# Between the stages of a two-layer decoder step: output stores, ring places of the mixer's weights, and the order of modulation products

## What was changed

It has five parts. The mixer of layer 1 takes places 6 to 10 (those of pair 30) in place of 0 to 4, so its first loads wait for all pairs but the last; the experts of layer 1 then begin in places 0 to 5. The modulation products around norms 1 to 4 are dealt out anew, and the last of five, unit 44, moves from beside the input projection of layer 1 to norm 4. The first expert loads of layer 0 wait for their place's modulation unit one by one. VectorE takes the reciprocal of norm 3 after three gated tiles in place of six, and leaves out two instructions at the end of the expert loop that prepare a further round. The three blocks of the output are each stored by SyncE when they are ready; before, SyncE stored two together and GpSimd the third. `unit_used` starts at 7 in place of 1, and all waits on it are raised by the same 6.

```diff
@@ -57,12 +57,13 @@
 NMOD = 6 * DT
 MOD_AT = [8, 10, 12, 14, 16, 18, 20, 22, 24, 26, 28, 30, 32, 32]
 MOD_MIX = 40
-LATE_AT = [44, 46, 48, 48, 48, 48, 48, 48, 48]
+LATE_AT = [45, 47, 48, 48, 48, 48, 48, 48, 48]
 NPAIR = NE // 2
 EBODY = 4
 NTURN = NPAIR // EBODY
 PU = 6
 RU = NPAIR * PU
+USED0 = PU + 1
 SEL_R = NPAIR + 2
@@ -453,12 +454,16 @@
         N1 = len(mix_units)
         U_SH = (N0 - 3, N1 - 3)
+        def mix_slot(n):
+
+            return n % MSLOTS + (PU if n >= N0 else 0)
+
         def mix_view(n):
-            return ring[:, n % MSLOTS, :].rearrange("p (a n) -> p a n", a=mix_units[n][2])
-
-        def eslot(j):
-
-            return (j + PU) % ESLOTS
+            return ring[:, mix_slot(n), :].rearrange("p (a n) -> p a n", a=mix_units[n][2])
+
+        def eslot(l, j):
+
+            return (j + (0 if l else PU)) % ESLOTS
         block = ctx.enter_context(nc.Block())
@@ -489,9 +494,9 @@
                     sp.wait_ge(S["shd_mm"], 8 * (l + 1))
             def mix_load(n):
-                if n >= MSLOTS:
+                if n >= MSLOTS and not N0 <= n < N0 + MSLOTS:
                     wait_used(n - MSLOTS)
-                sp.dma_start(ring[:, n % MSLOTS, :], mix_units[n][1]).then_inc(mload[n % MSLOTS], 16)
+                sp.dma_start(ring[:, mix_slot(n), :], mix_units[n][1]).then_inc(mload[n % MSLOTS], 16)
             for n in range(MSLOTS):
                 mix_load(n)
@@ -513,14 +518,14 @@
             def expert_load(l, pair2, j):
-                sp.dma_start(ring[:, eslot(j), :], expert_src(l, pair2 + (j // PU * 2 + j % 2), j % PU // 2)).then_inc(eload[eslot(j)], 16)
+                sp.dma_start(ring[:, eslot(l, j), :], expert_src(l, pair2 + (j // PU * 2 + j % 2), j % PU // 2)).then_inc(eload[eslot(l, j)], 16)
             def experts(l, last):
                 sp.wait_ge(S["htok_out"], 32 * (l + 1))
-                for n, j in sorted((last - 1 - ((last - 1 - j) % MSLOTS), j) for j in range(MSLOTS)):
+                for n in range(last - MSLOTS, last):
                     wait_used(n)
-                    expert_load(l, 0, PU + j)
+                    expert_load(l, 0, PU + n % MSLOTS)
                 sp.wait_ge(S["round_set"], l + 1)
                 first = sp.value_load(nrounds[0:1, 0:1], min_val=1, max_val=MAXR) if l else 0
                 end = sp.value_load(nrounds[0:1, l:l + 1], min_val=1, max_val=(l + 1) * MAXR)
@@ -528,16 +533,16 @@
-                            sp.wait_ge(S["unit_used"], r * RU + i * ESLOTS + (j + 1) + ONE)
+                            sp.wait_ge(S["unit_used"], r * RU + i * ESLOTS + (j + 1) + USED0)
...
                 if l == 0:
-                    sp.wait_ge(S["unit_used"], end * RU + ONE)
+                    sp.wait_ge(S["unit_used"], end * RU + (USED0 - PU))
@@ -547,6 +552,8 @@
             def free_slots(l):
                 for j in range(PU):
+                    if l == 0:
+                        sp.wait_ge(S["mod_mm"], MOD_AT[-1] + 3 + j)
                     expert_load(l, 0, j)
                 expert_load(l, 0, PU + MSLOTS)
@@ -558,7 +565,6 @@
                 load(ring[:, slot, :], w_mod[u], "moved")
             for n in range(N0 - 3, N0):
                 mix_load(n)
-            sp.wait_ge(S["mod_mm"], MOD_MIX)
             free_slots(0)
             experts(0, N0)
             for n in range(N0, N1):
@@ -566,9 +572,13 @@
                     free_slots(1)
                 mix_load(n)
             experts(1, N1)
-            sp.wait_ge(S["fin_sb"], 4)
-            sp.dma_start(y_prompt[0, 0:2 * TR, :].rearrange("(t p) d -> p t d", p=TR), xo[0:TR, 0:2, :]).then_inc(S["moved"], 16)
-            sp.wait_ge(S["moved"], 16 * (len(SIDE) + 2))
+            for t in range(2):
+                sp.wait_ge(S["fin_sb"], 2 * t + 2)
+                sp.dma_start(y_prompt[0, t * TR:(t + 1) * TR, :], xo[0:TR, t, :]).then_inc(S["moved"], 16)
+            sp.wait_ge(S["fin_sb"], 6)
+            sp.dma_start(y_prompt[0, 2 * TR:NPR, :], xo[0:NPR - 2 * TR, 2, :]).then_inc(S["moved"], 16)
+            sp.dma_start(y_sample[:, 0, :], xo[NPR - 2 * TR:TR, 2, :]).then_inc(S["moved"], 16)
+            sp.wait_ge(S["moved"], 16 * (len(SIDE) + 1 + 4))
         @block.gpsimd
@@ -576,8 +586,9 @@
             def load(dst, src, s):
                 pool.dma_start(dst, src).then_inc(S[s], 16)
-            for name in ("ht_sb", "gsil", "ghid", "os_a", "os_b", "unit_used", "wt_set"):
+            for name in ("ht_sb", "gsil", "ghid", "os_a", "os_b", "wt_set"):
                 pool.sem_inc(S[name], ONE)
+            pool.sem_inc(S["unit_used"], USED0)
             pool.sem_inc(S["cb_add"], BACK0)
             with nc.allow_non_contiguous_dma(reason="small vectors"):
@@ -680,10 +691,6 @@
             pool.wait_ge(S["store"], 192)
             pool.sem_inc(S["vs_stored"], 1)
             moe(1)
-            pool.wait_ge(S["fin_sb"], 6)
-            pool.dma_start(y_prompt[0, 2 * TR:NPR, :], xo[0:NPR - 2 * TR, 2, :]).then_inc(S["store"], 16)
-            pool.dma_start(y_sample[:, 0, :], xo[NPR - 2 * TR:TR, 2, :]).then_inc(S["store"], 16)
-            pool.wait_ge(S["store"], 224)
             pool.wait_ge(S["shift_out"], 48)
@@ -1105,7 +1112,7 @@
                         for b in range(EBODY):
                             done1 = r * NPAIR + i * EBODY + (b + 1)
                             nb = (b + 1) % 2
-                            s0 = eslot((b % 2) * PU)
+                            s0 = eslot(l, (b % 2) * PU)
                             def arrived_units(kind):
                                 for e in range(2):
@@ -1168,16 +1175,17 @@
             output_product(0, U_ABO, hT)
             pe.wait_ge(S["out_sb"], 4)
-            for k in (1, 2):
+            for k, units in ((1, (32, 34, 36)), (2, (36, 37, MOD_MIX))):
                 sum_squares(k)
-                mod_units(28 + 4 * k, 30 + 4 * k)
+                mod_units(units[0], units[1])
                 spread(k)
-                mod_units(30 + 4 * k, 32 + 4 * k)
+                mod_units(units[1], units[2])
             moe(0)
-            norm(3)
-            sum_squares(4)
-            mod_units(MOD_MIX, LATE_AT[0])
-            spread(4)
+            for k, units in ((3, (MOD_MIX, 41, 42)), (4, (42, 44, LATE_AT[0]))):
+                sum_squares(k)
+                mod_units(units[0], units[1])
+                spread(k)
+                mod_units(units[1], units[2])
             def beside_u(pos):
                 if pos == 2:
@@ -1530,7 +1538,7 @@
                         V.scalar_tensor_tensor(squares(k)[:, c, :], y[:, c, :], 1.0 / D, y[:, c, :], ALU.mult, ALU.mult).then_inc(S["sq_ready"], 1)
                     if c:
                         gate(c - 1)
-                    if c == 6 and not tile_ready:
+                    if c == 3 and not tile_ready:
                         inverse_root(k)
                 gate(DT - 1)
                 v(V.tensor_tensor(y[:, :, samples], y[:, :, samples], g[:, :, 1:NSEQ], ALU.mult))
@@ -1906,20 +1914,20 @@
...
                     dve.wait_ge(S["cb_add"], r * CB_R + DT * NPAIR + BACK0)
                     add_back(r * CB_R + DT * NPAIR)
                     dve.wait_ge(S["cb_add"], r * CB_R + CB_R + BACK0)
-                    V.memset(selT[3], 0.0)
-                    V.tensor_scalar(posm[0:TR, :, :], posm[0:TR, :, :], -float(CAP), None, ALU.add).then_inc(S["next"], 1)
                     with dve.If(r + 1 < end):
-                        dve.wait_ge(S["next"], r + 1)
+                        V.memset(selT[3], 0.0)
+                        V.tensor_scalar(posm[0:TR, :, :], posm[0:TR, :, :], -float(CAP), None, ALU.add).then_inc(S["next"], 1)
+                        dve.wait_ge(S["next"], r + (1 - l))
                         for j in range(2):
                             choose(2 * j)
                             take_slots(j, (r + 1) * SEL_R + (j + 1))
```

More of the change, by code:

```diff
@@ L535, in experts @@
                         for j in range(ESLOTS):
-                            sp.wait_ge(S["unit_used"], r * RU + (RU - ESLOTS) + (j + 1) + ONE)
+                            sp.wait_ge(S["unit_used"], r * RU + (RU - ESLOTS) + (j + 1) + USED0)
                             expert_load(l, 0, j)
                 if l == 0:
-                    sp.wait_ge(S["unit_used"], end * RU + ONE)
+                    sp.wait_ge(S["unit_used"], end * RU + (USED0 - PU))
             def expert_src(l, e, kind):
@@ L1410, in moe @@
                 with act.Fori(first, end) as r:
-                    act.wait_ge(S["unit_used"], r * RU + ONE)
+                    act.wait_ge(S["unit_used"], r * RU + USED0)
                     rows_in(r * XT_R)
@@ L1416, in moe @@
                             used0 = r * RU + i * (EBODY * PU) + b * PU
-                            act.wait_ge(S["unit_used"], used0 + 2 + ONE)
+                            act.wait_ge(S["unit_used"], used0 + 2 + USED0)
                             act.wait_ge(S["ghid"], done1 - 1 + ONE)
@@ L1422, in moe @@
```

(8 more changed lines are left out.)

## What the kernel has to compute

```python
def modulation(c, w_mod, b_mod):                      # per layer: 1024 x 6144
    m = jax.nn.silu(c) @ w_mod + b_mod
    return jnp.split(m[:, None, :], 6, axis=-1)
...
for layer in range(DEPTH):                            # DEPTH = 2
    sh1, sc1, g1, sh2, sc2, g2 = modulation(c, w['w_mod'][layer], w['b_mod'][layer])
    ng = w['norm_g'][layer]
    h = rmsnorm(x, ng[0]) * (1.0 + sc1) + sh1
    y = mixer(h)                                      # layer 0: mixer_ab; layer 1: gmlp_mixer, z = gelu(h @ w_in + b_in) first
    x = x + g1 * rmsnorm(y, ng[1])
    h = rmsnorm(x, ng[2]) * (1.0 + sc2) + sh2
    f = moe(h, ...)                                   # 64 experts of 1024 x 256, top 8, and a shared one
    x = x + g2 * rmsnorm(f, ng[3])
return x, ...
```

## Baseline

| what | before |
|---|---|
| device time, median of 3 | 1550.62 us (1550.04 to 1553.24) |
| span of the profiled execution | 1551.6 us |
| mean granted TensorE clock, share of full | 0.974 |
| TensorE products busy (PE) | 1472.9 us, 95% |
| VectorE busy (DVE) | 626.2 us, 40% |
| ScalarE busy (ACT) | 299.1 us, 19% |
| GpSimd busy (POOL) | 116.3 us, 7% |
| mean DMA rate | 337 GB/s |

### Profiler output for the unedited kernel

One profiled execution on the slowest core, in us unless ns is written; L12 is line 12 of the kernel. 1 busy time (PEld: TensorE's weight loads), 2 busy tenths in 40 slices (PEclk: granted clock), 3 DMA queues, 4 the chain that ended last, 5 costly groups with the idle time before them and its releaser, 6 DMA issues. The chain is left out here.

```text
span 1551.6 us, 29339 instructions
## 1 busy us (share of the span) xinstructions
PE 1472.9 (95%) x11071; PEld 982.9 (63%) x11071; DVE 626.2 (40%) x1628; ACT 299.1 (19%) x624; POOL 116.3 (7%) x122
## 2 busy tenths in 40 slices
PE   5999889989999999999998999799999999999996
PEld 2767777556666666666665688666666666666664
DVE  2038573723334343433335233733433334343434
ACT  0013112311111111111113221321111111111112
POOL 0000143000000000000000000100000000000000
PEclk8999798999999999999999999899999999999998
DMA  9996524779999999999993871389999999999971
GB/s 390 362 366 272 178 55 182 285 299 404 409 420 420 410 417 412 412 415 410 418 401 144 329 296 44 120 338 400 419 415 418 419 411 413 417 414 417 413 294 29
DMA packets 81361, 523.24 MB, mean 337 GB/s; under 512 B 14213, under 2 KB 14341, under 8 KB 21019
## 3 DMA queue, kind: packets, MB, share of 16 engines
q1 hardware_dynamic: 68587, 495.84, 78.6%
q0 software_dynamic: 12720, 26.63, 5.1%
HBM read 537.18 MB, written 4.74 MB: 349 GB/s over the span
## 5 line engine op out<-in xcount | busy, mean ns | idle before, releaser
L693 PE MATMUL psum<-ring,arena 128*64 128x256 f32 (+2 forms) x5552 | 706.7, 412 | 4.3 <-ACT arena L1264 2.3
L693 PEld LDWEIGHTS psum<-ring,arena 128*64 128x64 f32 (+1 forms) x5552 | 369.8, 139 | 297.8 <-issue 160.9
L1264 ACT ACTIVATE arena<-psum 128x256 f32<-128x256 f32 (+4 forms) x464 | 210.4, 489 | 1024.2 <-PE psum L693 529.0
L693 PE MATMUL psum<-arena 128*128 128x264 f32 (+2 forms) x1840 | 285.5, 324 | 4.1 <-DVE arena L1720 2.1
L693 PEld LDWEIGHTS psum<-arena 128*128 128x128 f32 (+1 forms) x1840 | 225.1, 171 | 62.7 <-issue 28.4
L1887 DVE TENSOR_TENSOR arena<-arena,psum 128x264 f32<-128x264 f32 x528 | 226.6, 429 | 9.3 <-PE psum L693 2.0
L693 PE MATMUL psum<-hT,ring 128*128 128x264 f32 x928 | 215.8, 390 | 6.2 <-DVE hT L1587 2.7
L693 PEld LDWEIGHTS psum<-hT,ring 128*128 128x128 f32 x928 | 176.4, 192 | 48.3 <-issue 19.9
L1914 DVE COPY arena<-psum 128x512 f32<-128x512 f32 x64 | 44.3, 692 | 274.1 <-PE psum L693 274.1
L654 POOL DMA_INDIRECT arena<-h_rows,slot_idx x68 | 67.6, 995 | 972.7 <-DVE slot_idx L1876 916.6
L696 PE MATMUL psum<-K,arena 128*128 128x128 f32 (+4 forms) x961 | 125.6, 270 | 7.3 <-DMA arena<-h_rows,slot_idx 5.4
(11 more groups left out here) (210 smaller groups left out, 478.8 us busy)
## 6 DMA issues: line engine op xcount, KB each, us to landing
ring<-in_moe_w_gate SPq DMA_DIRECT2D x128, 1024.0 KB, 11.4
ring<-in_moe_w_up SPq DMA_DIRECT2D x128, 1024.0 KB, 12.6
ring<-in_moe_w_down SPq DMA_DIRECT2D x128, 1024.0 KB, 9.5
ring<-in_w_mod SPq DMA_DIRECT2D x48, 1024.0 KB, 9.0
ring<-in_ab_w_in SPq DMA_DIRECT2D x13, 1024.0 KB, 7.8
ring<-in_gm_w_in SPq DMA_DIRECT2D x8, 1024.0 KB, 8.6
ring<-in_ab_w_out SPq DMA_DIRECT2D x4, 1024.0 KB, 5.7
ring<-in_gm_w_out SPq DMA_DIRECT2D x4, 1024.0 KB, 6.9
```

Source lines behind the costliest of these rows:

```text
L693: return nc.tensor.matmul(out, lhsT, rhs, start=start, stop=stop)
L1264: return nc.scalar.activation(out, in_, func, **kw)
```

## Expected

Bound by waiting chains where the change acts, at the layer passage and the end; minus 4.1, 1.0, 0.7, 0 (layer 0) and 3 sum to minus 8.8 us, or 1541.8; range 1538.5 to 1546.0.

## Timing with the edit

| | before | after |
|---|---|---|
| device time, median of 4 | 1551.93 us (1550.04 to 1555.6) | 1539.41 us (1537.05 to 1540.99) |
| span of the profiled execution | 1551.6 us | 1539.2 us |
| mean granted TensorE clock | 0.974 | 0.978 |

A forecast was written before the change was run, and what follows sets the result against it.

The forecast's parts named there:

- the passage with the earlier root: Layer 0 to layer 1: spread of the norm's root earlier, minus 4.1; leftover VectorE instructions and earlier root, minus 0.7.
- The landing at the end: End of the kernel: SyncE issues the last store at once, data there by 1546 instead of 1548.0; minus 3.
- The passage: Layer 0 to layer 1: the norm's spread comes after about 1.92 us of modulation products instead of 6.04; minus 4.1.
- the step that failed: Passage between layers: four modulation products take 6.04 us, are worth 3.84, and about 2.2 is waiting for loads.
- Unit 44 (the fifth block) in a hole: Input projection of layer 1: the fifth modulation block leaves it for a hole behind the spread; minus 1.0.
- VectorE's two leftover instructions and the earlier root: After each expert loop and at the norm's root: minus 0.7 for both layers.
- Layer 0: Modulation blocks in layer 0 only change places; the three now following the spread end when they did: 0.
- The counter-case: Layer 1 input projection: weights wait for places freed one by one, stall about 12 us, time 1554; slower 0.04.

## Afterwards

### Why the prediction was right in direction and 3.7 us short

The prediction was 1541.8 us, a gain of 8.8; measured were 1539.41 and a gain of 12.5. The main cause of the outcome is the end of the kernel, 5.9 of the 12.4 us between the two profiles; the passage between the layers and the mixer behind it gave 3.3, layer 0 from its router to the end of its experts 2.8, and 0.4 is chance. Two terms came out larger than forecast (the end by 2.9, layer 0 by 2.8) and the passage with the earlier root smaller (2.45 for 4.8), so that the sum came as near as it did is in part luck. The forecast counted from 1550.62 us, and with a fourth execution the kernel before is at 1551.93; so the time itself came 2.4 us below the forecast, the gain 3.7 above it.

- **The landing at the end: about right in size, for a reason that was half right.** The prediction read 3 us from the landing of the last store: GpSimd's lands 6.3 us after VectorE's last rows, SyncE's would land at most 4.3 after. With the change it lands 3.6 us after, 2.65 us sooner than before. But the cause was not the engine that issues: when GpSimd alone was given the last block again, it landed 3.8 us after the rows, and when SyncE sent the first two blocks as one 704 KB store, the landing went back to 6.35; 2.1 of these 2.7 us are the issue of the last small store, which took 2.42 us in place of 0.34. Sending each block when it is ready is what brought the landing forward. The Trainium skill, page "DMA: Bandwidth & Descriptors", section "Latency and other measured facts", gives a first byte of about 0.6 us to a DMA of SyncE and about 1 us to one of GpSimd; by that the engine is worth some 0.4 us, an estimate; here the landings with GpSimd and with SyncE, 3.78 and 3.63 us after the rows, differ by 0.15.
- **The term that was missing.** Before, the span ended 3.6 us after the last landing, with the change 0.35. The prediction counted to the landing and not to the end of the program, and so left out 3.25 us. They are GpSimd's: with a late wait alone added to GpSimd, and no store, the landing stayed where it was (3.5 us after the rows), SyncE then stood 3.3 us at the meeting of all engines, and the span ended 7.0 us after the last rows in place of 4.0. What GpSimd does in these 3.3 us no record shows.
- **The passage: the step that failed is the sentence that 2.2 of the 6.04 us of four modulation products were a wait for their loads.** With the loads asked for about 30 us ahead and the four products left where they were, they took 6.13 us, and the first input product came no sooner than before (19.55 us after the sums of norm 3, before 19.24). It was the clock: before the change, 0.59 of full in those products, after 0.50 in the stretch of small sums before them, where TensorE was busy 3.29 of 4.70 us. With TensorE's gaps at norm 4 filled by products whose result nothing reads the granted clock stayed at 1.00, and two products took 1.90 us in place of 3.64. So two products at the half clock hold the spread for 3.64 and not 1.92 us, and it came 2.6 us earlier and not 4.1. The Trainium skill, page "TensorE: Matmul & The Clock Gate", section "Part 1: The HAM clock gate", says that the clock has two levels, 1.2 and 2.4 GHz; the trace agrees, 0.50 and 1.00, and 0.59 is a stretch in which it rose, from 0.50 up to 859.0 us to 1.00 from 859.4.
- **Unit 44 (the fifth block) in a hole: right in size.** The mixer of layer 1 became 0.85 us shorter (103.90 to 103.05), predicted 1.0; in all seven kernels with that move it takes 103.04 to 103.07. No run undoes the move alone.
- **What the early loads gave was room, not speed.** Units 40 and 41, two of the four, now stand at norm 3. Their loads are asked for one pair earlier; at the old time, 838.75 us with 9.0 us to land, they would have come after unit 40 starts there, 1.2 us behind the first sums of norm 3. This is argued: the old places together with the new order were not tried. With the early loads kept and both units put back at norm 4, the passage from the sums of norm 3 to the first input product took 19.55 us in place of 16.79 (19.24 before), 2.5 of the 2.76 by a later spread and the rest by a later load of the input weights.
- **VectorE's two leftover instructions and the earlier root: put at 0.7 without a working, worth about 0.2.** In the last layer nothing changed, 10.90 us from the last sums to the last rows in both. VectorE still began its next work 0.89 us after its last add, so the two instructions had run within that time. At norm 3 the spread came 0.79 us earlier, but the first sum of norm 4 only 0.18; no run undoes the earlier root alone.
- **Layer 0: put at 0, was 2.8.** The prediction looked at the order of the modulation products and not at the loads that the change also sends earlier. The new order gave nothing clear: with the loads held back again the stretch took 570.6 us, before 569.65. The expert weights are asked for from 279.2 and not from 289.2 us; between 285 and 289 us the queues move 422 GB/s, before 12. So the weights leave the queues sooner, and the two stores of token rows by GpSimd land in 10.3 and 4.1 us in place of 14.7 and 8.4, and the wait for the first gathered row is 2.5 in place of 4.2 us. With the loads held back again and all else left it was 5.5 us. With the change the first expert products start 1.6 us earlier after the sums of norm 1; the other 1.2 of the 2.8 us is that they took 5.27 in place of 6.46 us, at a granted clock of 0.69 for 0.56. That second part is not steady: in the other kernels with early loads these products took 3.67 to 6.44 us.
- **Chance.** The first stretch (+0.67) has the same products in both kernels, and in the routing of layer 1 (-1.08) only the places of the expert loads differ. Over the eight kernels profiled here the first stretch took 272.1 to 274.9 us, and the router of layer 1 up to its first expert product 35.7 to 37.3 us in the seven with the change and 36.8 before, so neither difference can be put down to the change.

The counter-case, a stall of the input projection of about 12 us on places freed late, a size that was not worked out from rows, did not come: the first input product waited 0.74 us, for ScalarE and not for a load.

### What to carry to other kernels

Time the end of a kernel in two parts, from the last result to the last landing and from the landing to the end of the span: here the first fell by 2.7 us because each block was sent as it was ready, the second by 3.3 because GpSimd had no late wait. A long busy time of a product behind a stretch of small products with gaps is first to be read with the granted clock of that stretch, and only then as a wait for its load. When a wait before loads is loosened, look for what comes behind those loads in the queues, not only for who uses them.

### What the runs showed of the hardware

- The program ended about 3.3 us later when GpSimd had a late wait: 0.35 to 0.5 us from the last landing to the end of the span without such a wait, in five kernels, 3.5 to 3.7 with it, in three kernels, one of which gave GpSimd nothing to store.
- A 32 KB store that SyncE issued behind stores of 704 and 320 KB held its queue for 2.42 us, in one run; behind stores of 352, 352 and 320 KB it took 0.34 or 0.35 us in five.
- With the change TensorE's granted clock was 1.00 from the sums of norm 3 up to 847.3 us and 0.50 from about 849.3. Before it fell, TensorE had done products with gaps of 0.70, 1.34 and three times 0.36 us between them. With the gaps at norm 4 filled the clock was 1.00 from these sums to the spread of norm 4.
